# Attention mask added by VectorE in the pass that takes the maximum, and a new spread of the convolution taps

### What does this kernel compute?

```python
h = rmsnorm(x, mix_norm)
zq, zk, zv, zc, zg = split(h @ w_in)
q, k = partial_rope(rmsnorm(zq)), partial_rope(rmsnorm(zk))
s = einsum(q, k_band) * 64 ** -0.5            # per block of 128 queries, 256 keys
s = where((delta >= 0) & (delta < 128) & (kpos >= 0), s, -1e30)
m = maximum(max(s), sink)
pr = exp(s - m); denom = sum(pr) + exp(sink - m)
a = (pr / denom @ v_band) @ attn_proj
ca, cb = split(zc)
u = causal_depthwise_conv(ca * sigmoid(cb), dw_w, dw_b)     # 31 taps, 1024 channels
c = silu(layernorm(u)) @ conv_proj
x = x + (sigmoid(ga) * a + sigmoid(gb) * c) @ w_out
```

### Which lines change?

Before, TensorE puts the mask into each score bank with a bf16 matmul by the identity and adds the scores on top. After, the scores are written alone, and VectorE runs one `tensor_tensor_reduce` per head: it adds the mask (now float32 in the constants) to the scores in PSUM, writes the sum back and delivers its row maximum. The load of the mask and its two bf16 copies go. Of the 248 taps, fourteen more are issued ahead of the first group, and most groups hold one tap fewer; after the last group's filler the counts of the remaining calls stand as before.

```diff
             def scores(i):
...
-                pe.wait_ge("maskB")
...
-                for kv in range(2):
-                    e.matmul(two[kv][:, :].rearrange("p (u k) -> p u k", u=2)[:, :, lo:256], identB[:, :],
-                             maskB[:, lo:256].unsqueeze(1).to_broadcast([128, 2, 256 - lo]), start=True, stop=False)
                 for u in range(2):
                     for kv in range(2):
...
-                                       kd[64 * kv:64 * kv + 64, 128 * (n - 1) + lo:128 * (n + 1)], start=False, stop=u == 1)
+                                       kd[64 * kv:64 * kv + 64, 128 * (n - 1) + lo:128 * (n + 1)], start=True, stop=True)
...
-            load("mask", P8[:, 0, :], io["mask"])
...
# ScalarE, soft(i)
                 act.wait_ge("nm", i)
+                act.wait_ge("mx", i)
...
# VectorE
             gate(0)
             conv(10)
             for j in range(1, 4):
                 after(("ca", j))
-                conv(6 if j > 1 else 0)
+                conv(7 if j > 1 else 0)
                 after(("cb", j))
-                conv(6 if j > 1 else 0)
+                conv(7 if j > 1 else 0)
                 gate(j)
             after("v")
-            conv(5)
+            conv(6)
...
             for tile in range(9):
                 after(("rope", tile))
-                conv(5)
+                conv(6)
...
             def filler(what, j):
                 after((what, j))
-                conv(5)
                 if what == "cb":
                     gate(j)
-                elif what == "gb":
+                conv(5 if taps_done[0] < 137 else 4)
+                if what == "gb":
                     gate_b(j)
...
# VectorE, soft(i)
-                m2 = mx.rearrange("p (u a) -> p u a", a=2)
...
                 for par in range(2):
-                    ins = e.tensor_reduce(m2[:, :, par], ps(("sc", i, par))[:, :].rearrange("p (u k) -> p u k", u=2)[:, :, lo:256], AX.X, ALU.max)
+                    for u in range(2):
+                        s = ps(("sc", i, par))[:, 256 * u + lo:256 * u + 256]
+                        ins = e.tensor_tensor_reduce(out=s, in0=s, in1=mask[:, lo:256], scale=1.0, scalar=-3.0e38, op0=ADD, op1=ALU.max,
+                                                     accum_out=mx[:, 2 * u + par:2 * u + par + 1])
```

More of the change, by code:

```diff
@@ L33, in shape_constants @@
     glob[:, 260] = 1.0 / D
-    c1 = np.zeros((128, 1152), np.float32)
+    c1 = np.zeros((128, 1280), np.float32)
     d = p % 64
[L36 to L40, removed]
     qi = np.arange(128)[:, None]
@@ L52, in shape_constants @@
             st[i] = -sin[d[i] % 8] if d[i] < 8 else sin[d[i] % 8]
-    c1[:, 128:640] = ct
-    c1[:, 640:1152] = st
+    c1[:, 0:512] = ct
+    c1[:, 512:1024] = st
+    c1[:, 1024:1280] = mask
     c2 = np.zeros((128, 384), np.float32)
@@ L65, in shape_constants @@
         c2[:, 320 + 16 * g:336 + 16 * g] = (w / np.minimum(t + 1, w))[None, :]
-    return glob, c1, c2, mask
+    return glob, c1, c2
 class Book:
@@ L159, in build @@
         CB = cursor[0]
-        c1 = at("c1", CB, [128, 1152])
-        maskB = at("maskB", CB + 4608, [128, 256], BF16)
-        identB = at("identB", CB + 5120, [128, 128], BF16)
+        c1 = at("c1", CB, [128, 1280])
         c2 = at("c2", CB, [128, 384])
         ident, ones, epsc = cg[:, 0:128], cg[:, 128:256], cg[:, 256:257]
-        ropeC, ropeS = c1[:, 128:640], c1[:, 640:1152]
+        ropeC, ropeS, mask = c1[:, 0:512], c1[:, 512:1024], c1[:, 1024:1280]
         inclT = c2[:, 0:128]
@@ L1078, in sync_program @@
             make_early()
-            weights(ends[last_down("f1")] + 2)
-            sp.wait_ge("gemm", last_down("f1"))
-            sp.wait_ge("kept", early_pieces()[-1])
-            load("mask", P8[:, 0, :], io["mask"])
             weights(ends["cp", 7] + 2)
@@ L1983, in vector_program @@
             after(("ca", 0))
-            e.tensor_copy(identB[:, :], ident).then_inc(*dve.tick("mask", ("identB",)))
             reciprocal("mix", 4)
             after(("cb", 0))
-            dve.wait_ge("ld", "mask")
-            e.tensor_copy(maskB[:, :], P8[:, 0, :]).then_inc(*dve.tick("mask", ("maskB",)))
             gate(0)
@@ L2806 @@
     a = {n: np.asarray(v) for n, v in inputs.items()}
-    glob, c1, c2, mask = shape_constants()
+    glob, c1, c2 = shape_constants()
     GL, GN = gain_layout()
@@ L2824 @@
             gains[:, c:c + k] = v.reshape(k, 128).T
-    shapes = {"x": (D, T), "p": (256, T), "mem": (D, MEM), "cg": glob.shape, "c1": c1.shape, "c2": c2.shape, "mask": mask.shape, "gains": gains.shape}
+    shapes = {"x": (D, T), "p": (256, T), "mem": (D, MEM), "cg": glob.shape, "c1": c1.shape, "c2": c2.shape, "gains": gains.shape}
     first = Book(None)
@@ L2839 @@
     build(nc, declare(nc, {**shapes, "w": w.shape}), Book(first), plan)
-    arrays = {"x": a["x"][0].T, "p": a["p"][0, 0].T, "mem": a["mem_2"][0].T, "cg": glob, "c1": c1, "c2": c2, "mask": mask, "gains": gains, "w": w}
+    arrays = {"x": a["x"][0].T, "p": a["p"][0, 0].T, "mem": a["mem_2"][0].T, "cg": glob, "c1": c1, "c2": c2, "gains": gains, "w": w}
     r = run_bass_kernel_spmd(nc, [{f"in_{n}": np.ascontiguousarray(v) for n, v in arrays.items()}], core_ids=[0])
```

### What does the profiler show before the change?

The page is one execution under the profiler, slowest core; times in us unless marked ns, Lnnn a source line. Parts: engine busy times, 40 slices in busy tenths (PEclk is TensorE's granted clock), DMA queues, the critical chain, the costliest instruction groups (busy, mean ns, idle before and its releaser), DMA issues. The chain is left out here.

```text
span 1973.1 us, 26314 instructions
## 1 busy us (share of the span) xinstructions
PE 1956.6 (99%) x10250; PEld 1598.9 (81%) x10250; DVE 1210.1 (61%) x1702; ACT 869.2 (44%) x1289; POOL 14.7 (1%) x31
## 2 busy tenths in 40 slices
PE   9999999999999999999999999999999999999998
PEld 7888888888767888888888888787888788888887
DVE  6667565588889645665545456676564456544534
ACT  6544343434777353543323245742654443222222
POOL 0000000000000000000000000010000000000000
PEclk9999999999999999999999999999999999999999
DMA  7898887454333553354555433551143222222231
GB/s 253 299 299 295 288 288 263 158 196 160 127 119 116 192 191 114 122 193 160 174 170 180 137 110 112 194 166 62 53 140 118 96 87 106 96 97 99 93 105 67
DMA packets 91163, 310.57 MB, mean 157 GB/s; under 512 B 10360, under 2 KB 12920, under 8 KB 91040
## 3 DMA queue, kind: packets, MB, share of 16 engines
q1 hardware_dynamic: 89888, 307.50, 45.8%
q10 hardware_dynamic: 1152, 1.38, 0.2%
HBM read 264.72 MB, written 43.53 MB: 156 GB/s over the span
## 5 line engine op out<-in xcount | busy, mean ns | idle before, releaser
L365 PE MATMUL ps<-Hh,whi 128*128 128x512 f32 x1456 | 575.1, 395 | 2.3 <-ACT P L1320 2.1
L369 PE MATMUL ps<-Hh,wlo 128*128 128x512 f32 x1456 | 567.9, 390 | 0.0
L366 PE MATMUL ps<-Hl,whi 128*128 128x512 f32 x1456 | 567.2, 390 | 0.0
L1126 ACT CAST whi<-raw 128x1024 fp32r<-128x1024 f32 (+3 forms) x352 | 350.3, 999 | 373.9 <-PE ps L369 330.8
L1831 DVE TENSOR_TENSOR wlo<-raw,whi 128x1024 fp32r<-128x1024 f32 (+3 forms) x273 | 313.0, 1152 | 156.7 <-ACT whi L1126 150.1
L365 PEld LDWEIGHTS ps<-Hh,whi 128*128 128x128 f32 x1456 | 273.7, 188 | 66.4 <-issue 4.3
L366 PEld LDWEIGHTS ps<-Hl,whi 128*128 128x128 f32 x1456 | 273.8, 188 | 58.1 <-issue 2.4
L369 PEld LDWEIGHTS ps<-Hh,wlo 128*128 128x128 f32 x1456 | 273.6, 188 | 57.7
L1955 DVE SCALAR_TENSOR_TENSOR cacc<-upad,gains,cacc 128x512 f32<-128x512 f32 x232 | 160.2, 745 | 0.7
L1905 DVE SCALAR_TENSOR_TENSOR x<-ps,x 128x512 f32<-128x512 f32 x79 | 54.6, 691 | 149.2 <-PE ps L369 149.2
L1881 DVE TENSOR_TENSOR scr<-ps,Rt 128x512 f32<-128x512 f32 x92 | 63.2, 687 | 54.9 <-PE ps L369 40.4
(11 more groups left out here) (386 smaller groups left out, 2876.4 us busy)
## 6 DMA issues: line engine op xcount, KB each, us to landing
raw<-in_w SPq DMA_DIRECT2D x390, 512.0 KB, 4.2
low_parts<-lo SPq DMA_DIRECT2D x58, 512.0 KB, 4.5
wlo<-low_parts SPq DMA_DIRECT2D x58, 512.0 KB, 3.2
late_low_parts<-lo SPq DMA_DIRECT2D x21, 512.0 KB, 5.2
wlo<-late_low_parts SPq DMA_DIRECT2D x21, 512.0 KB, 3.2
raw<-in_w SPq DMA_DIRECT2D x16, 384.0 KB, 3.1
raw<-in_w SPq DMA_DIRECT2D x17, 256.0 KB, 2.6
out<-y SPq DMA_DIRECT2D x8, 256.0 KB, 2.0
```

The lines of the kernel that those rows point to most:

```text
L365: e.matmul(out, h[:, kk, :], a, start=part != "last" and k + kk == 0, stop=False)
L366: e.matmul(out, h[:, kk, :], c, start=False, stop=False)
L369: ins = e.matmul(out, lo[:, kk, :], a, start=False, stop=done)
L1126: e.copy(whi[i % WS][:, 0:n], raw[i % RAWS][:, 0:n]).then_inc(*act.tick("whi", ("whi", i)))
```

### What were the times without the change?

| what | value |
|---|---|
| three timed runs | 1975.1, 1973.82, 1973.47 us; median 1973.82 us |
| profiled execution | span 1973.1 us from first to last instruction; no other time of it is recorded |
| TensorE busy in the span | 1956.6 us, 99% |
| VectorE busy | 1210.1 us, 61% |
| ScalarE busy | 869.2 us, 44% |
| granted TensorE clock, mean | 0.998 |

### What was predicted before the run?

TensorE was taken to bound the kernel almost everywhere, VectorE nearly level in the groups. Of 7.7 us saved on TensorE, a little over half, 4.8 us, was expected to remain: 1969.0 us, range 1964.5 to 1976.5 us.

### Faster or slower?

Change in run time: +0.89%.

After the change the kernel takes 1991.02 us (median of four runs, 1989.89 to 1992.31), before it 1973.91 us (four runs). The ratio is 1.0089, 95% interval 1.0077 to 1.0101: 17.1 us slower.

The account below looks back on a forecast made before the run.

Parts of the forecast that it names:

- TensorE's saving: Attention groups: without mask matmuls TensorE saves 0.54 us per wide group, 7.7 us over twelve wide and four narrow groups.
- comparing VectorE's load before and after: Attention groups: the maxima's extra 0.8 us is set against 0.69 us per tap removed, so VectorE's load hardly changes.
- VectorE would become the pacer: Attention groups: TensorE's load falls half a microsecond per group, VectorE then sets the pace; only part of 7.7 us comes through.
- The price of the new operation: Wide group's maxima on VectorE: four fused add-and-maximum operations take 2.1 us, against 1.28 us for two reductions.
- The road to a slower kernel that was named: Wide groups: fused operations of 0.65 us or more add 0.6 us net each on VectorE; 1977 us; slower: chance 0.20.
- The late start: Before the groups: fourteen taps, 9.6 us, nearly fill VectorE's idle time; first softmax may start one to three microseconds later.

### Why was the prediction wrong?

Forecast was 1969.0 us, faster by 4.8 us; measured was 1991.02 us, slower by 17.1 us.

**The main cause, which the forecast did not price at all:** the diff changed the order of VectorE's work in the four fillers (its work between two softmaxes) that hold a gate of the convolution. Before, five taps came ahead of the gate; after, the gate comes first. The gate's second step needs ScalarE's sigmoid, which stands behind the scaling of the probabilities (1.71 us), a weight cast (1.03 us) and a table load (1.28 us). VectorE used to run taps through them; now it idles, 15.5 us in four waits where it was 2.9 us, and the next softmax, next in VectorE's order, starts late by as much. TensorE in its turn waits for that softmax: 12.3 us behind ScalarE's exponentials where it was 2.1 us. With that order alone put into the kernel before, the time rose by 12.4 us, and the four groups behind a gate grew by 3.0 to 3.3 us each, as they do after the change (2.9 to 3.5 us).

**Only the first gate had to move, and that belongs to the taps in front.** By the code, after fourteen more taps the filler at the first gate reaches the first tap of the channel tile that this gate produces. With the taps put ahead of the gates again wherever that is possible, the change took 1982.42 us, 8.6 us less than as it was; the group behind the first gate stayed 2.6 us longer than before, those behind the other three 0.25 to 0.5 us.

**TensorE's saving was read rightly and did not count.** The step was 0.54 us per wide group. Where TensorE ran its groups without waiting, they came 8.62 us apart, against 9.16 us before: exactly that. But while the masks were there, TensorE set the pace of the plain groups; without them another limit did, at 9.21 us.

**The step that failed for the rest: comparing VectorE's load before and after.** The forecast added up durations and let a tap removed pay for a longer maximum, with only part of TensorE's saving lost. The sum itself came out: VectorE was busy in the groups for 128.2 us, before 129.4. But after the change the plain groups are held by a loop through two engines: ScalarE copies the attention output, VectorE forms its low part, takes the maxima, ScalarE takes the exponentials, scales them, casts a weight, copies the transposes and the next output. The taps stand beside that loop, so taking one away gave nothing (9.21 us per group with four taps and with five), and the longer mask pass stands in it, so the loop grew by all of its 0.35 us, from 8.87 to 9.21 us. That carried it past the 9.16 us that TensorE had needed with its masks, so the whole saving was lost there. With the mask pass alone, old taps and old order, the kernel took 6.3 us more. VectorE's softmaxes were some 0.34 us further apart at nearly every step, behind the gates too. That VectorE would become the pacer was right, as far as it went: with the loop cut (VectorE takes the next maxima ahead of the low part of the attention output, mask pass alone) and five taps, VectorE's own sequence took 9.07 us a group, still more than TensorE needs.

**The price of the new operation was too high.** The guess was 2.1 us for four add-and-maximum operations, 0.8 us more than the two reductions; measured is 1.66 us against 1.31 us, 0.35 us more. The road to a slower kernel that was named, 0.65 us or more per operation, was not taken: they start 0.38 us apart. The slower side came by another way.

**The late start was right in kind, and its size in part by luck.** The taps in front filled VectorE (53.2 of 54 us and 42.3 of 45 us busy), as forecast. But they moved VectorE's first maximum only from 487.97 to 488.66 us, 0.7 us. The first softmax came 1.0 us later, at the edge of the one to three foreseen, because the longer mask pass added the other 0.35 us.

The moved gate and the mask pass, each run alone, cost 12.4 and 6.3 us; they add up to 18.7 us, against 17.1 us for the whole. What the new tap counts do by themselves was not run, so the 1.6 us between them, of the size of the medians' spread, stays open.

### What carries over to other kernels?

Read a diff for the order of instructions on each in-order engine before adding up durations: work that stood ahead of a wait for another engine hid that wait, and moving it behind cost the whole wait here. Where two engines hand a result back and forth in every step, price a change by whether it stands in that loop or beside it; where the loop sets the pace, an operation in it is paid in full, one taken from beside it returns nothing until the loop is cut. And work off the busiest engine is worth something only if no loop or other engine's sequence lies as close above it as here: 8.62 us on TensorE beside 9.07 us of VectorE's own sequence and 9.21 us of the loop.

### What did the runs show of the hardware?

The fused operation with its maximum is two instructions on VectorE, 0.42 to 0.47 us for 128x256 in PSUM and a read of the accumulator of 0.14 us, but the reads lie over the next operation: four such pairs started 0.38 us apart, and narrow ones of 128x128 0.25 us apart. The Trainium skill, page "VectorE: DVE Perf Modes", section "Two Vector instructions with no wait between them", says that an operation which also writes out its accumulator is two instructions; the trace agrees, with 64 reads for 48 wide and 16 narrow operations.

TensorE's clock fell behind the waits. In the changed kernel with the taps put ahead of the gates and the maxima ahead of the low part of the attention output, TensorE idled for 1.39, 0.76 and 1.90 us within 7 us, and the busy time by stretch shows a granted clock of 0.67 on average in the ten microseconds that hold these waits:

```profile
495.00:505.00 10.00, 9.71 (x50) 7.54 (x48) 7.36 (x22) 5.29 (x13) 0.00 (x0) 1.00 0.37 130
505.00:515.00 10.00, 6.23 (x26) 4.45 (x27) 9.29 (x25) 7.46 (x21) 0.00 (x0) 0.67 0.32 106
```

Matmuls of 512 columns then started 0.43 us apart in place of 0.23 us, the lower level, 1.2 GHz, against 2.4 GHz. The changed kernel as it was shows the same where TensorE waits in the groups: 0.83 on average from 545 to 555 us and from 565 to 575 us. Before the change it was 1.00 throughout the groups. So a wait that TensorE takes in the groups can cost more than its own length where TensorE sets the pace behind it.
